# Where paired products end and where their side work stands: sums finished in PSUM, taps placed by room

### Which function is being tuned?

```python
h = rmsnorm(x, norm_g)
p = jnp.einsum('btd,dn->btn', h, w_in)
...
conv_a, new_buf_a = causal_dwconv(a_c * a_u, buf_a, conv_a_w)       # 3 taps
o_a = jax.nn.silu(a_z) * (a_b * conv_a)
...
glu_v, glu_g = jnp.split(c_glu, 2, axis=-1)
conv_c, new_buf_c = causal_dwconv(glu_v * jax.nn.sigmoid(glu_g), buf_c, conv_c_w)   # 31 taps
conv_c = conv_c + conv_c_b.astype(dt)
o_c = jax.nn.silu(c_z) * jax.nn.silu(layernorm(conv_c, ln_c_g, ln_c_b))
...
proj = jnp.einsum('btnw,nwd->btnd', branches, w_br)
gates = jax.nn.sigmoid(g_all.reshape(bsz, T, N_BRANCH, D_MODEL))
y = jnp.einsum('btd,de->bte', jnp.sum(gates * proj, axis=2), w_out)
return x + y, states
```

### What does the change do?

The sums of quarters 21 and 12 are written back into their PSUM bank instead of an SBUF tile, and what follows (sigmoid, gate product, final product) reads that bank; a bank is taken again when its quarter is used up (`EATS`). The products behind these sums are placed step by step behind P4 and P3 (`gated_part`, `ext_even`). Each pair has a list of steps for taps, by its kind; the order of the pairs is changed. In the head phase the three ScalarE copies and GpSimd subtractions of combined blocks, which stood with `comb` step 5 (plan step 11), are `comb_split` at steps 14, 16 and 18.

```diff
@@ -139,13 +139,17 @@
         if h:
             for i in range(6):
                 tasks.setdefault(2 * i + 1, []).append(("comb", h - 1, i))
+            for c in range(3):
+                tasks.setdefault(14 + 2 * c, []).append(("comb_split", h - 1, c))
         phase(late(ret(h), z(h + 3)), tasks)
     tasks = spread(attention(7), 0, 1.5)
     for i in range(6):
         tasks.setdefault(22 + i, []).append(("comb", 3, i))
     for k in range(4):
-        tasks[29 + 2 * k] = [("comb4", k)]
+        tasks[31 + 2 * k] = [("comb4", k)]
+    for c in range(3):
+        tasks.setdefault(28 + c, []).append(("comb_split", 3, c))
     glu0 = [("cv", cols(4096, 0), 0), ("cg", cols(4608, 0), 0)]
     phase(late(glu0, z(7)) + [("g", ("wg", n), n) for n in gate_units[:PLAIN_GATES]], tasks)
     n1 = len(units)
@@ -175,34 +179,49 @@
     def tasks_at(at, *steps):
         late_tasks.setdefault(at, []).extend(steps)
-    for what in (glu(1), None, conv_a(0), out_a(0), None, conv_a(1), glu(2), None, out_a(1), None, conv_a(2), glu(3),
-                 None, out_a(2), None, conv_a(3), None, out_a(3), None, None, None, None, None, out_c(0), out_c(2),
+    room = []
+    for what in (glu(1), None, conv_a(0), None, out_a(0), None, conv_a(1), None, out_a(1), glu(2), None, conv_a(2), None,
+                 out_a(2), glu(3), None, conv_a(3), None, out_a(3), None, None, None, None, out_c(0), out_c(2),
                  None, None):
         kind = what or gate_pair()
+        at = 14 * len(pairs)
         if kind[0] == "cvcg":
-            tasks_at(14 * len(pairs) + 16, ("ext_out", kind[1]))
+            tasks_at(at + 16, ("ext_out", kind[1]))
         if kind[0] == "abaz":
-            tasks_at(14 * len(pairs) + 16, ("spill", 8 + kind[1]))
+            tasks_at(at + 16, ("spill", 8 + kind[1]))
         if kind[0] == "cz":
-            tasks_at(14 * len(pairs) + 16, ("spill", 12 + kind[1]), ("spill", 13 + kind[1]))
+            tasks_at(at + 16, ("spill", 12 + kind[1]), ("spill", 13 + kind[1]))
         if kind[0] == "acau":
             for k in range(AW):
-                tasks_at(14 * len(pairs) + 15 + 2 * k, ("tap_a", kind[1], k))
+                tasks_at(at + 15 + 4 * k, ("tap_a", kind[1], k))
+        short = bool(pairs) and pairs[-1][0] == "acau"
+        free = {"cvcg": (0, 1, 5, 6, 9, 10, 13), "acau": (0, 1, 2, 5, 6, 9, 10), "abaz": (0, 1, 2, 5, 6)}.get(
+            kind[0], (0, 2, 6, 10, 12) if short else (0, 1, 2, 5, 6, 9, 10, 11, 12, 13))
+        room.append([at + s for s in free])
         pairs.append(kind)
     nw = len(pairs)
+    room[0] = room[0][1:]
+    first_pair = {("cvcg", g): w for w, (kind, g, _) in enumerate(pairs) if kind == "cvcg"}
+    spots = [(w, s) for w, slots in enumerate(room) for s in slots]
     for g in range(4):
         for i in range(1, CW):
-            tasks_at(68 * g + int(2.25 * (i - 1)), *([("tap0", g)] if i == 1 else []), ("tap", g, i))
+            while spots[0][0] <= first_pair.get(("cvcg", g), -1):
+                spots.pop(0)
+            w, s = spots.pop(0)
+            tasks_at(s, *([("tap0", g)] if i == 1 else []), ("tap", g, i))
             if i == 8:
-                tasks_at(68 * g + int(2.25 * (i - 1)) + 1, ("tap_s", g))
+                tasks_at(spots.pop(0)[1], ("tap_s", g))
+                spots.pop(0)
         if g < 2:
-            tasks_at(68 * g + 68, ("hist", g + 2))
+            tasks_at(s + 3, ("hist", g + 2))
+    at = s + 1
     for b in range(3):
-        tasks_at(276 + 11 * b, ("ln0", b))
-        tasks_at(279 + 11 * b, ("ln1", b))
-        tasks_at(283 + 11 * b, ("ln2", b))
+        tasks_at(at + 9 * b, ("ln0", b))
+        tasks_at(at + 3 + 9 * b, ("ln1", b))
+        tasks_at(at + 6 + 9 * b, ("ln2", b))
     for g in range(4):
-        tasks_at(309 + 3 * g, ("ln3", g))
+        tasks_at(at + 28 + 3 * g, ("ln3", g))
+    assert at + 28 + 9 <= 14 * 23 + 8, at
     for k in range(4):
         tasks_at(14 * (nw - 2) + 3, ("oload", 0, k))
         tasks_at(14 * (nw - 2) + 9 + 3 * k, ("osplit", 0, k))
...
@@ -433,20 +452,28 @@
 SIG_KEYS = sorted(SIG, key=SIG.get)
+EATS = {
+    "cvcg": {(P4, 1): [(21, 0)], (P3, 0): [(12, 0), (21, 1)], (P3, 1): [(12, 1)]},
+    "acau": {(P4, 0): [(21, 0)], (P4, 1): [(21, 1)], (P3, 0): [(12, 0)], (P3, 1): [(12, 1)]},
+    "abaz": {(P4, 1): [(21, 0)], (P3, 0): [(12, 0), (21, 1)], (P3, 1): [(12, 1)]},
+    "cz": {(P2, 0): [(22, 0)], (P2, 1): [(22, 1), (11, 0)], (P4, 0): [(11, 1)], (P4, 1): [(21, 0)], (P3, 0): [(21, 1)],
+           (P3, 1): [(12, 0), (12, 1)]},
+    "g": {},
+}
...
                     pe.wait_ge(s1_done, n)
                     if kind == "g":
                         last[nb] = (sgt_ready, SIG[(w, 11, tp)] + 1)
+                    elif kind == "cz":
+                        last[nb] = (eaten, EAT[(w, 11, tp)])
                     else:
                         e, c = FREED[("prod", w, i, tp)]
                         last[nb] = (freed[e], c)
                 if i == P4:
                     pe.wait_ge(u3_done, n)
-                    last[nb] = (r21_done, n)
+                    last[nb] = (sgt_ready, SIG[(w, 21, tp)] + 1) if kind in ("g", "cvcg") else (eaten, EAT[(w, 21, tp)])
                 if i == P3:
                     pe.wait_ge(r22_done, n)
-                    last[nb] = (r12_done, n)
+                    last[nb] = (sgt_ready, SIG[(w, 12, tp)] + 1) if kind == "g" else (eaten, EAT[(w, 12, tp)])
...
-                    elif (w - 1, 21, tp) in EAT:
-                        act.wait_ge(eaten, EAT[(w - 1, 21, tp)])
                     else:
-                        act.wait_ge(sgt_ready, SIG[(w - 1, 21, tp)] + 1)
+                        act.wait_ge(r21_done, n - 2)
...
-                    sigmoid_part((w, 21, tp), s1[:, :])
+                    sigmoid_part((w, 21, tp), b_bank)
                 elif i == P3 and signed(kind, i):
                     act.wait_ge(r12_done, n)
-                    sigmoid_part((w, 12, tp), u2[:, :])
-            def comb(k, i):
-                if i == 5:
-                    act.wait_ge(comb_ready, k + 1)
-                    for c in range(3):
-                        act.activation(c_hi[c][:, k, :, :], c_raw[c][:, k, :, :], ACT.Copy).then_inc(comb_hi, 1)
+                    sigmoid_part((w, 12, tp), c_bank)
+            def comb_split(k, c):
+                act.wait_ge(comb_ready, k + 1)
+                act.activation(c_hi[c][:, k, :, :], c_raw[c][:, k, :, :], ACT.Copy).then_inc(comb_hi, 1)
...
+            def comb_split(k, c):
+                pool.wait_ge(comb_hi, 3 * k + c + 1)
+                pool.tensor_tensor(c_lo[c][:, k, :, :], c_raw[c][:, k, :, :], c_hi[c][:, k, :, :].bitcast(F32),
+                                   ALU.subtract).then_inc(comb_lo, 1)
...
                 if i == P6:
                     dve.wait_ge(blk_done, done)
                     dve.wait_ge(s1_done, n)
-                    if before == "g":
-                        dve.wait_ge(sgt_ready, SIG[(w - 1, 12, tp)] + 1)
+                    if w:
+                        dve.wait_ge(r12_done, n - 2)
                     TT(u2, b_bank, s1, ALU.add).then_inc(u2_done, 1)
                 elif i == P7:
                     dve.wait_ge(blk_done, done)
                     if before in ("g", "cvcg"):
                         dve.wait_ge(sgt_ready, SIG[(w - 1, 22, tp)] + 1)
+                    if before in ("cvcg", "acau", "abaz", "cz"):
+                        dve.wait_ge(eaten, EAT[(w - 1, 12, tp)])
                     if w == 0:
                         for s in gp_out:
                             dve.wait_ge(s, 16 * (3 * PLAIN_GATES // 2))
@@ -1990,100 +2016,119 @@
                     dve.wait_ge(u3_done, n)
                     TT(u3, c_bank, u3, ALU.add).then_inc(r22_done, 1)
                 elif i == P2 and kind == "abaz":
-                    dve.wait_ge(blk_done, done)
-                    TT(ta[:, even], a_bank, ta[:, even], ALU.mult).then_inc(freed["V"], 1)
                     g22 = sgt_of((w, 22, tp))
                     dve.wait_ge(r22_done, n)
                     own(TT(u3, u3, g22[:, :], ALU.mult))
+                    dve.wait_ge(blk_done, done)
+                    TT(ta[:, even], a_bank, ta[:, even], ALU.mult).then_inc(freed["V"], 1)
                     own.wait()
                     own(TT(ta[:, odd], u3, ta[:, odd], ALU.mult))
-                    own.wait()
-                    dve.sem_inc(eaten, 1)
                 elif i == P2 and kind == "cz":
                     g22 = sgt_of((w, 22, tp))
                     dve.wait_ge(r22_done, n)
                     own(TT(u3, u3, g22[:, :], ALU.mult))
                     own.wait()
                     own(TT(cc[info + 1][:, odd], u3, cc[info + 1][:, odd], ALU.mult))
-                    dve.wait_ge(blk_done, done)
-                    g11 = sgt_of((w, 11, tp))
-                    TT(cbt[tp][:, :], a_bank, g11[:, :], ALU.mult).then_inc(freed["V"], 1)
-                    dve.wait_ge(freed["V"], FREED[("prod", w, i, tp)][1])
```

(154 more changed lines are left out.)

### What does the profiler show before the change?

One profiled execution on the slowest core, in us unless ns is written; L12 is line 12 of the kernel. 1 busy time (PEld: TensorE's weight loads), 2 busy tenths in 40 slices (PEclk: granted clock), 3 DMA queues, 4 the chain that ended last, 5 costly groups with the idle time before them and its releaser, 6 DMA issues.

```text
span 1575.3 us, 26776 instructions
## 1 busy us (share of the span) xinstructions
PE 1509.5 (96%) x10433; PEld 1466.2 (93%) x10433; DVE 927.1 (59%) x1796; ACT 493.7 (31%) x989; POOL 673.8 (43%) x488
## 2 busy tenths in 40 slices
PE   8899999999999999999899999999888999999998
PEld 7899999999898999999899999999888999999886
DVE  6553342466666744556977787787556523886532
ACT  5332323232323233233233323323453342221211
POOL 4321212211222221487576667667546764761100
PEclk9999999999999999999999999999999999999999
DMA  4120212212121221322122212223222367665321
GB/s 168 48 105 28 83 41 70 76 49 85 28 85 43 70 72 35 122 74 73 62 78 85 76 50 86 96 82 96 69 76 75 119 205 246 189 194 160 113 84 70
DMA packets 63989, 144.38 MB, mean 92 GB/s; under 512 B 7656, under 2 KB 36344, under 8 KB 63736
## 3 DMA queue, kind: packets, MB, share of 16 engines
q1 hardware_dynamic: 56616, 116.62, 23.0%
q0 software_dynamic: 6048, 21.73, 3.8%
q10 hardware_dynamic: 1200, 4.33, 0.7%
HBM read 107.01 MB, written 35.64 MB: 91 GB/s over the span
## 4 chain that ended last, share of the span: by engine, by line
PE 71%; DVE 19%; issue 4%; ACT 2%; POOL 2%; DMA 2%; SPq 0%; DVEq 0%; ACTq 0%; POOLq 0%
PE bank L1056 9%; PE bank L1058 8%; PE bank L1057 8%; PE bank L1103 7%; PE bank L1105 7%; PE bank L1104 7%; PE bank L1121 4%; PE bank L1122 4%; PE bank L1123 4%; PE bank L1310 2%; PE bank L1311 2%; PE bank L1312 2%; DVE xt L1851 1%; DVE sums_ps L2398 1%; PE sums_ps L1251 1%
## 5 line engine op out<-in xcount | busy, mean ns | idle before, releaser
L1056 PE MATMUL bank<-h_hi,w_hi 128*128 128x352 f32 x1032 | 345.5, 335 | 8.7 <-DVE h_lo L1830 5.4
L1058 PE MATMUL bank<-h_hi,w_lo 128*128 128x352 f32 x1032 | 333.9, 324 | 0.0
L1057 PE MATMUL bank<-h_lo,w_hi 128*128 128x352 f32 x1032 | 333.4, 323 | 0.0
L1685 POOL TENSOR_TENSOR w_lo<-stage,w_hi 128x1024 fp32r<-128x1024 f32 x45 | 108.1, 2402 | 370.5 <-ACT w_hi L1352 370.4
L1685 POOL TENSOR_TENSOR t_lo<-stage,t_hi 128x512 fp32r<-128x512 f32 x140 | 189.5, 1360 | 138.2 <-ACT t_hi L1352 138.1
L1103 PE MATMUL bank<-h_hi,t_hi 128*128 128x264 f32 x864 | 247.0, 286 | 1.1 <-DVE part L1989 1.1
L1104 PE MATMUL bank<-h_lo,t_hi 128*128 128x264 f32 x864 | 245.7, 284 | 0.0
L1105 PE MATMUL bank<-h_hi,t_lo 128*128 128x264 f32 x864 | 245.1, 284 | 0.0
L1103 PE MATMUL bank<-c_hi,t_hi 128*128 128x264 f32 x648 | 191.0, 295 | 31.4 <-DVE part L1980 27.9
L1056 PEld LDWEIGHTS bank<-h_hi,w_hi 128*128 128x128 f32 x1032 | 195.8, 190 | 10.5 <-DVE h_lo L1830 6.0
L1057 PEld LDWEIGHTS bank<-h_lo,w_hi 128*128 128x128 f32 x1032 | 196.3, 190 | 0.1
(11 more groups left out here) (345 smaller groups left out, 2894.2 us busy)
## 6 DMA issues: line engine op xcount, KB each, us to landing
stage<-in_wa SPq DMA_DIRECT2D x64, 512.0 KB, 3.4
piece<-g_rows SPq DMA_DIRECT2D x96, 176.0 KB, 2.7
stage<-in_wg SPq DMA_DIRECT2D x32, 512.0 KB, 3.8
g_rows<-sgt SPq DMA_DIRECT2D x112, 132.0 KB, 1.9
o_raw<-o_rows SPq DMA_DIRECT2D x16, 528.0 KB, 6.1
stage<-in_wb SPq DMA_DIRECT2D x32, 256.0 KB, 2.9
xr<-in_xtok SPq DMA_DIRECT2D x9, 512.0 KB, 3.5
xt<-in_xT SPq DMA_DIRECT2D x6, 704.0 KB, 8.5
```

The lines of the kernel that those rows point to most:

```text
L1056: pe.matmul(out, hi, h_hi[:, k, tok(b)], start=(k == 0), stop=False)
L1057: pe.matmul(out, hi, h_lo[:, k, tok(b)], start=False, stop=False)
L1058: mm = pe.matmul(out, lo, h_hi[:, k, tok(b)], start=False, stop=(k == KD - 1))
L1685: pool.tensor_tensor(lo, split_src(item), hi.bitcast(F32), ALU.subtract).then_inc(lo_done, 1)
```

### How long did it take before?

| | us |
|---|---|
| median time | 1578.77 |
| time of the profiled execution | 1577.08 |
| its span | 1575.3 |
| TensorE busy | 1509.5 (96%) |
| VectorE busy | 927.1 (59%) |
| ScalarE busy | 493.7 (31%) |
| GpSimd busy | 673.8 (43%) |
| TensorE waits for the sum `u2` (L1980) at P7, 15 times | 27.9 |
| TensorE waits for `sw` (L2297) in the heads, 4 times | 12.5 |

### What did the forecast say?

TensorE was taken as the bound, busy 1509.5 of 1575.3 us, so only gaps could close. Terms 8 + 12 + 1 + 2 = 23 us off 1578.8 gave 1556 us, range 1543 to 1571 us.

### Did it help?

Change in run time: -1.3%.

The changed kernel takes 1560.72 us (median of 4 runs, 1555.6 to 1561.52) where the one before took 1579.35 us beside it: 18.6 us less, ratio 0.9871 with a 95% interval of 0.9858 to 0.9884. The ratio is that of the means of the runs (1559.6 against 1580.0 us), so it shows a little more than the medians. Its profiled execution took 1561.5 us, with a span of 1559.7 us.

A forecast was written before the change was run, and what follows sets the result against it.

The forecast's parts named there:

- 8 us in the heads: Heads, 400 to 600 us: later, one-by-one copies of combined blocks take 7 to 9 us off TensorE's waits for sw.
- 12 in the pairs: Pairs, 679 to 1111 us: fewer taps in crowded pairs, spread tail products and finishing in PSUM take 12 us off.
- 1 in the norm: Layer norm, 1111 to 1207 us: parts stand 9 instead of 11 steps apart, same chain; 1 us off.
- 2 of clock: Heads and pairs: the clock, 0.97 and 0.99 there, gives back perhaps 2 us more when they are gapless.
- The argument by product length: Pairs: finishing in PSUM shrinks VectorE's work, as an SBUF product takes 882 ns, a sum with one PSUM operand 430.
- The rival: Third and fourth banks held until the gate is applied: TensorE waits 2 us in 12 pairs, about 1583 us; slower: 0.06.

### Why the prediction held in its total, and which terms did not

The forecast was 1556 us, 23 us off, from four terms: 8 us in the heads, 12 in the pairs, 1 in the norm, 2 of clock. Measured were 1560.7 us, 18.6 us off. The direction and the range held. Of the sum, one term was missing, one was too small and one had the wrong sign, and the last two nearly cancel, which is luck.

**Main cause.** The kernel is faster because TensorE waits less, ahead of the fourth product of a pair, for the sum `u2` that VectorE makes of the first two: ahead of the norm that wait came 11 times for 16.5 us before, and 3 times for 10.1 us after, of which 6.7 us are in the very first pair and have another cause, told below. Two halves of the change do it: with the old steps of taps, order of pairs and spacing of the norm the kernel took 1567.0 us, with sums and tail products back in SBUF, and all tail products (those with the gates) behind the last product of a pair, 1566.9 us, with both halves 1560.7 us. Each alone is worth some 9 us, with the changed head phase taken at 2.6 us, and the second adds some 6. Both act on VectorE's queue: fewer taps ahead of `u2`, or less tail work ahead of it. With the old head phase both halves together gain 15.6 us (1578.9 to 1563.3), and the later copies of combined blocks bring 7.7 us more (to 1555.6); 5.1 us of that are lost in the first pair of the changed kernel.

**Heads, forecast 8 us.** The step was that ScalarE stands at its copies of combined blocks and that TensorE, behind it, waits for `sw`. It held: with the copies put back at step 11 (and the additions of the last combined operand in their old place both times) the kernel took 1563.3 us against 1555.6 us, 7.7 us, and TensorE's wait for `sw` was 12.5 us against 6.7. By the traces the changed kernel gains 6.5 us in the heads. But one link was read wrongly, that VectorE's `sw` waits for ScalarE's queue: this wait is 55.2 us in 38 times in the whole kernel before and 55.4 us in 39 times after. The delay went by `cn`. ScalarE stood 4.67 us, made its three copies and only then `t`, for which VectorE's `cn` waited, and `sw` came behind it. First the kernel before and then the changed one, at the same place:

```profile
418.13 1.71 ACT L1577 ACTIVATE c_hi<-c_raw 128x528 fp32r<-128x528 f32 x3 [4.67 <-DVEq L2101]
...
420.13 0.35 DVE L2311 SCALAR_TENSOR_TENSOR cn<-cn,cst,sums_ps 128x128 f32<-128x128 f32 x1 [2.09 <-ACT t L1501]
...
421.29 0.46 PE L1223 MATMUL sums_ps<-v,sw 128*128 128x128 f32 x2 [3.91 <-DVE sw L2297]
```

```profile
421.01 0.46 PE L1252 MATMUL sums_ps<-v,sw 128*128 128x128 f32 x2 [1.98 <-DVE sw L2342]
```

**The term that was missing.** The sum took the whole change of the head phase as a gain. The four groups of additions for the last combined operand also moved, from steps 29 to 35 to steps 31 to 37, and the copies they need from 27 to 28, 29 and 30. VectorE then waited 25.0 us instead of 12.0 for GpSimd's last `c_lo`, and its additions ran 12 us into the first pair, where the last of them took 5.25 us. ScalarE and the first tap stood behind it, and `u2` behind them. TensorE waited 6.7 us there, in a stretch of 28 us at a granted clock of 0.88, and lost 9.0 us of its lead over the kernel before within that pair. With these steps alone put back the kernel took 1555.6 us. So 5 us of the possible gain were lost there, about what the result falls short of the forecast.

**Pairs, forecast 12 us and 2 of clock.** The mechanism held and the size was short, mostly in the clock. With the additions in their old place, so that the first pair is undisturbed, TensorE gains 17.2 us from the first pair to the twentieth (6.2 to 23.4 us ahead at the same count of matmuls). In that stretch, first of the kernel before and then of the one with the additions in their old place, it has 16.9 and 6.4 us of idle time:

```profile
679.20:1092.50 413.30, 396.37 (x3194) 393.47 (x3193) 316.32 (x440) 135.94 (x286) 289.57 (x230) 0.99 0.24 77
```

```profile
673.00:1069.10 396.10, 389.70 (x3194) 389.34 (x3193) 302.65 (x435) 138.80 (x288) 290.31 (x228) 1.00 0.25 80
```

So 10.5 us come from gaps. The other 6.7 us are busy time of the same matmuls, 396.4 against 389.7 us, with the granted clock at 0.99 and then 1.00, where the forecast had 2 us. In the changed kernel itself the disturbed first pair eats part of both.

**The argument by product length was half right.** The prediction set 882 ns for a product from two SBUF tiles against 430 ns for a sum with a PSUM operand. These are means. In the changed kernel the shapes of 128x264 show what is behind them, the product that stays in SBUF and the one in PSUM (min/median/max ns):

```profile
L2021 DVE TENSOR_TENSOR part<-part,sgt x8: 423/426/1527, 782.5 to 1070.2; 128x264 f32<-128x264 f32 x8
```

```profile
L2127 DVE TENSOR_TENSOR bank<-bank,sgt x20: 430/431/442, 787.5 to 1228.6; 128x264 f32<-128x264 f32 x20
```

The SBUF product is no slower by its median; it is slow at times. The PSUM one never is. Three of the eight SBUF products took 1.52 to 1.53 us, and each of the three had a GpSimd instruction beside it from start to end; the five of 423 to 426 ns had none, or one for part of their time. Of the 20 PSUM products 18 had one beside them for over half of their time, and stayed within 430 to 442 ns. One of the slow ones:

```profile
864.34 1.42 POOL L1711 TENSOR_TENSOR t_lo<-wsum,t_hi 128x512 fp32r<-128x512 f32 x1 [2.81 <-ACT t_hi L1381]
864.53 1.52 DVE L2021 TENSOR_TENSOR part<-part,sgt 128x264 f32<-128x264 f32 x1
```

The longest is the addition in the first pair that was told above:

```profile
681.05 5.25 DVE L2159 TENSOR_TENSOR t4f<-t4f,h_lo 128x528 f32<-128x528 f32 x1
...
681.90 3.83 POOL L1771 TENSOR_TENSOR h_lo<-t4f,h_hi 128x528 fp32r<-128x528 f32 x3
```

An addition of 0.71 us at best took 5.25 us, and three GpSimd subtractions ran in full beside it. In the kernel before these subtractions began at 685.7 us, long after the last addition, which began at 671.1; the later place brought the two together. The Trainium skill, page SBUF — State Buffer, section Who interferes with whom, states that a VectorE instruction with two SBUF inputs contends with a GpSimd instruction that reads SBUF, and that one with at most one SBUF input, outside the 2-port modes, does not. The trace agrees: 423 to 1527 ns with two SBUF tiles, 430 to 442 ns with one of the inputs in PSUM. With the sums in PSUM but the even tail products behind the last product of the pair, as before, the kernel took 1563.2 us, 2.5 us more than the changed one, so where the products stand has a part of the 6 us as well. How much of the rest is the shorter products is only argued.

**Norm, forecast 1 us off.** It went the other way: TensorE is idle 85.00 - 68.04 = 17.0 us in the 85 us of the norm, against 13.4 us in the 85.5 us (1109.5 to 1195 us) of the kernel before. Behind it the kernel before idles 2.1 us more and the changed one 0.1; from the twentieth pair to the last the net is 0.7 us lost, and 2.1 us lost with the additions in their old place. No run changed the norm's spacing alone, so why it lost is open.

**The rival.** It was that held banks make TensorE wait at the next pair, 24 us in all; its working gives 1580 us and not the 1583 that it states. In the changed kernel only two waits are of a kind that a held bank gives, for a sigmoid on a bank, 2.2 us together near the norm. With the old steps of taps and order of pairs, though, such waits come to 4.6 us in four times, 1.9 us of them until a quarter had been used up.

### What carries over to other kernels?

When a diff moves side work later in an in-order plan, follow each moved step to its first reader and to the engine that has it in its queue next: the later copies gained 7.7 us, and the additions behind them took 5 back in the next phase. Look also at what the moved step will then run beside: the last addition grew from 0.71 us at best to 5.25 us next to GpSimd. Two remedies for the same wait don't add: price the second by what the first leaves. To shorten what stands ahead of a critical sum on VectorE, either place side work by how full each stage is, or take the work off the contended path; then look where the next heavy block lands (here the norm on a pair with products).

### What did the runs show that was not expected?

Additions and products of VectorE from two SBUF tiles are now and then far longer than usual: 426 ns in the median and up to 1527 ns for 264 columns, 0.71 us at best and up to 5.25 us for 528, the longest beside three GpSimd subtractions. The same product with an operand in PSUM stayed within 430 to 442 ns in 20 of 20, although GpSimd worked beside 18 of them. And one wait of 6.7 us costs more than itself: in the 28 us around it the granted clock was 0.88, 1.00 where the wait was absent, and the next pair started 9.0 us later against the kernel before, 2.3 us more than the wait.
